# One signal per input tile, an earlier issue of the first weights, and three broadcast transfers behind them

## The edit

The one semaphore of the three input loads becomes three. SyncE's wait before the weights is for token tile 0 alone. VectorE begins with tile 0's statistics when that tile is there, waits for tile 1 and for the meta rows when it comes to them, and does the second half of the next tile's statistics after the centring of the present one. The three broadcasts move down GpSimd's program, behind its memsets and masks, and behind a wait for the first weights (slot0_loaded).

```diff
@@ SyncE
             sp.dma_start(poles[:, 0:3, :], a["poles"]).then_inc(S["poles_loaded"], 16)
-            sp.wait_ge(S["x_loaded"], 16 * (TT + 1))
+            sp.wait_ge(S["x0_loaded"], 16)
@@ ScalarE
-            for t in range(TT):
-                act.dma_start(tokA[:, t, :], a["x"][0, t * P:(t + 1) * P, :]).then_inc(S["x_loaded"], 16)
-            act.dma_start(meta, a["meta_tokens"]).then_inc(S["x_loaded"], 16)
+            act.dma_start(tokA[:, 0, :], a["x"][0, 0:P, :]).then_inc(S["x0_loaded"], 16)
+            act.dma_start(tokA[:, 1, :], a["x"][0, P:SEQ, :]).then_inc(S["x1_loaded"], 16)
+            act.dma_start(meta, a["meta_tokens"]).then_inc(S["meta_loaded"], 16)
@@ VectorE
-            dve.wait_ge(S["x_loaded"], 48)
             tiles0 = [(tokA[:, 0, :], P), (tokA[:, 1, :], P), (meta, META)]
 
-            def stats0(r):
-
+            for r in range(3):
                 x, n = tiles0[r]
-                for c in range(2):
-                    half_stats(r, x, n, c)
+                if r == 0:
+                    dve.wait_ge(S["x0_loaded"], 16)
+                    half_stats(r, x, n, 0)
+                half_stats(r, x, n, 1)
                 variance(r, n, "x")
-
-            stats0(0)
-            for r in range(3):
                 if r < 2:
-                    stats0(r + 1)
+                    dve.wait_ge(S["meta_loaded" if r else "x1_loaded"], 16)
+                    half_stats(r + 1, *tiles0[r + 1], 0)
                 inverse(r, "x", r)
-                x, n = tiles0[r]
                 centred(x, x, n, r).then_inc(S["x_normed"], 1)
@@ GpSimd
-            for c, v in enumerate((a["ln0_g"], a["ln0_b"])):
-                pool.dma_start(bc0[:, c, :], v.partition_broadcast(P)).then_inc(S["bc_rows_loaded"], 16)
-            pool.dma_start(convR[:, 0:2 * D], b_in[C_V:C_I].partition_broadcast(P))\
-                .then_inc(S["bcvo_loaded"], 16)
             G.memset(rowone[:], 1.0).then_inc(S["rowone_ready"], 1)
...
+            pool.wait_ge(S["slot0_loaded"], 16)
+            for c, v in enumerate((a["ln0_g"], a["ln0_b"])):
+                pool.dma_start(bc0[:, c, :], v.partition_broadcast(P)).then_inc(S["bc_rows_loaded"], 16)
+            pool.dma_start(convR[:, 0:2 * D], b_in[C_V:C_I].partition_broadcast(P))\
+                .then_inc(S["bcvo_loaded"], 16)
             pool.wait_ge(*drained("xT", KT - 1))
```

## The program it belongs to

```python
def _layer_norm(x, g, b):
    xf = x.astype(jnp.float32)
    mu = jnp.mean(xf, axis=-1, keepdims=True)
    var = jnp.mean(jnp.square(xf - mu), axis=-1, keepdims=True)
    y = (xf - mu) * lax.rsqrt(var + LN_EPS)
    return (y * g.astype(jnp.float32) + b.astype(jnp.float32)).astype(x.dtype)

h = _layer_norm(jnp.concatenate([meta, x], axis=1), ln0_g, ln0_b)
p = h @ w_in[layer] + b_in[layer]
u_s5, q, k, v, o_pre, i_pre, f_pre, g_s5, g_m = _split_columns(p)
y_s5 = _s5_mixer(u_s5, ...)      # a linear recurrence over the 272 rows
```

## Where the time went without the edit

| what | before |
|---|---|
| median of three executions | 1014.02 us |
| profiled execution: its own time | 1012.52 us |
| profiled execution: span in the trace | 1010.8 us |
| granted TensorE clock, mean over the span | 0.971 |
| busy: TensorE, VectorE, ScalarE, GpSimd | 93%, 50%, 30%, 9% |
| two loads of tokA: issued at 0.93 us and behind it; issue to landing | 4.2 and 5.4 us |
| load of meta rows: issued at 1.86 us; issue to landing | 5.6 us |
| ln0_g, ln0_b broadcasts: issued at 5.36 and 5.92 us; issue to landing | 5.3 and 6.0 us |
| b_in broadcast: issued at 6.45 us; issue to landing | 12.3 us |
| VectorE's first statistics start | 7.51 us |
| TensorE's first projection matmul starts | 19.39 us |

### One profiled run, no edit

The page is one execution under the profiler, slowest core; times in us unless marked ns, Lnnn a source line. Parts: engine busy times, 40 slices in busy tenths (PEclk is TensorE's granted clock), DMA queues, the critical chain, the costliest instruction groups (busy, mean ns, idle before and its releaser), DMA issues.

```text
span 1010.8 us, 12850 instructions
## 1 busy us (share of the span) xinstructions
PE 940.6 (93%) x4986; PEld 648.7 (64%) x4986; DVE 506.0 (50%) x1048; ACT 307.6 (30%) x578; POOL 85.9 (9%) x140
## 2 busy tenths in 40 slices
PE   4999999998994899999969999989978999999996
PEld 3784468867843899999858876764454445444442
DVE  6599998447228555555453445542241333333234
ACT  4412112423011454445333161254142222222212
POOL 5701310000006000000000001000000000000000
PEclk9999999999997899999979999998979999999999
DMA  9622444332333455455422425211148999999971
GB/s 359 250 84 84 176 157 168 113 137 82 127 121 129 136 215 191 167 180 215 187 84 84 165 86 208 84 38 47 61 168 335 416 408 397 398 414 402 411 285 68
DMA packets 22498, 197.98 MB, mean 196 GB/s; under 512 B 2752, under 2 KB 2880, under 8 KB 4656
## 3 DMA queue, kind: packets, MB, share of 16 engines
q1 hardware_dynamic: 16128, 157.45, 40.0%
q0 software_dynamic: 6000, 38.72, 9.7%
q10 hardware_dynamic: 320, 1.11, 0.3%
HBM read 196.22 MB, written 1.05 MB: 195 GB/s over the span
## 4 chain that ended last, share of the span: by engine, by line
PE 72%; DVE 19%; ACT 5%; DMA 2%; issue 1%; ACTq 0%; DVEq 0%
PE bank L441 14%; PE bank L990 11%; PE bank L621 6%; PE bank L622 6%; PE bank L623 6%; PE bank L1014 5%; PE bank L954 4%; PE bank L449 3%; PE bank L808 3%; PE bank L1028 3%; DVE state_region L1646 1%; PE bank L754 1%; DVE split L1769 1%; PE bank L794 1%; DVE state_region L1624 1%; DMA weight_ring<-in_stream 1%
## 5 line engine op out<-in xcount | busy, mean ns | idle before, releaser
L441 PE MATMUL bank<-hT,weight_ring 128*128 128x256 f32 (+1 forms) x768 | 172.8, 387 | 2.8 <-DMA weight_ring<-in_stream 2.8
L441 PEld LDWEIGHTS bank<-hT,weight_ring 128*128 128x128 f32 x768 | 146.9, 192 | 27.7 <-DMA weight_ring<-in_stream 2.9
L621 PE MATMUL bank<-split 128*128 128x256 f32 (+1 forms) x384 | 125.9, 328 | 17.5 <-DVE split L1769 17.5
L622 PE MATMUL bank<-split 128*128 128x256 f32 (+1 forms) x384 | 125.5, 327 | 0.0
L623 PE MATMUL bank<-split 128*128 128x256 f32 (+1 forms) x384 | 125.1, 326 | 0.0
L990 PE MATMUL bank<-weight_ring,gate_region 128*64 128x512 f32 x512 | 114.0, 598 | 0.0
L1769 DVE TENSOR_TENSOR split<-weight_ring,split 128x1024 fp32r<-128x1024 f32 x64 | 77.7, 1256 | 40.9 <-ACT split L1259 33.0
L621 PEld LDWEIGHTS bank<-split 128*128 128x128 f32 x384 | 76.0, 198 | 24.1 <-issue 14.4
L623 PEld LDWEIGHTS bank<-split 128*128 128x128 f32 x384 | 76.0, 198 | 5.2
L622 PEld LDWEIGHTS bank<-split 128*128 128x128 f32 x384 | 76.0, 198 | 5.1
L990 PEld LDWEIGHTS bank<-weight_ring,gate_region 128*64 128x64 f32 x512 | 35.5, 138 | 66.9 <-issue 65.0
(11 more groups left out here) (458 smaller groups left out, 1307.6 us busy)
## 6 DMA issues: line engine op xcount, KB each, us to landing
weight_ring<-in_stream SPq DMA_DIRECT2D x42, 2048.0 KB, 8.0
weight_ring<-in_experts_gu SPq DMA_DIRECT2D x64, 1024.0 KB, 8.3
state_region<-in_experts_dn POOLq DMA_DIRECT2D x32, 1024.0 KB, 7.7
state_region<-in_ln_g POOLq DMA_DIRECT2D x3, 512.0 KB, 5.3
state_region<-in_ln_b POOLq DMA_DIRECT2D x3, 512.0 KB, 6.0
tokA<-in_x ACTq DMA_DIRECT2D x2, 512.0 KB, 4.8
conv_region<-in_b_in POOLq DMA_DIRECT2D x1, 1024.0 KB, 12.3
out<-tokB SPq DMA_DIRECT2D x2, 512.0 KB, 2.7
```

Source lines behind the costliest of these rows:

```text
L441: last = nc.tensor.matmul(o, w[:, k, c0:c0 + P], xT[:, k, n0:n1], start=(k == 0), stop=(k == nk - 1))
L621: nc.tensor.matmul(o, l(HI), r(HI), start=start, stop=False)
L622: nc.tensor.matmul(o, l(HI), r(LO), start=False, stop=False)
```

## Measured

The edit hardly moved the run time (+0.29%).

| what | before | after |
|---|---|---|
| median, 20 executions each | 1013.04 us | 1015.75 us |
| ratio of after to before, 95% interval | | 1.0029 (1.0018 to 1.0039) |
| span of the profiled execution | 1010.8 us | 1014.2 us |
| mean granted TensorE clock | 0.971 | 0.966 |

(Two executions of before that took 1120 and 1932 us are outside the ratio.) By the ratio the kernel became about 2.9 us slower. A gain of 3.4 us had been forecast.

A forecast was written before the change was run, and what follows sets the result against it. The prediction took the first weights to bound the kernel where the change acts; starting TensorE's projection at 15.95 instead of 19.39 us gave 1014.02 - 3.4 = 1010.6 us, moved to 1010.4 for the lower execution of before, range 1007.5 to 1012.8.

The forecast's parts named there:

- A gain of 3.4 us: TensorE's projection start: claimed to move from 19.39 to 15.95 us, a gain of 3.4 us passed on to the recurrence.
- the first weights bound the start: Kernel start: weights issued at 7.51 us take 11.84; issued at 5.1 instead, they land at 12.5 to 13.5 us.
- The 3 us of TensorE's wait: Before TensorE's projection at 19.39 us: ScalarE copies hT from 16.38, so 3 us were put to the weights alone.
- the next wait: Before TensorE's projection: centring ends near 13.4 us, hT starts near 15.5, first tile takes 0.48, projection from about 15.95.
- The moved broadcasts are issued near 13 us and should land by 21: GpSimd's moved broadcasts: claimed issued near 13 us and landed by 21, in time for its four operations.
- end near 31, ahead of the 34.8 us: GpSimd's four operations, 9.7 us long: claimed to end near 31 us, before ScalarE needs state_region at 34.8.
- the rest of the chain shifts whole: From the recurrence to the kernel's end: the 3.4 us gain is kept, 1014.02 to 1010.6 us.
- The way named for the slow side: Broadcasts share engines with 7 MB of weights, land near 31 us; recurrence 3 us later, 1017 us; chance of slower 0.07.

## Review

### Why the prediction was wrong

The main cause of the measured outcome: the two broadcasts of ln0_g and ln0_b were moved to 14 us, where three 2 MB weight chunks are queued ahead on the same DMA engines, so ln0_b lands at 31.21 us instead of about 11.9. GpSimd's four operations, which apply ln0_g and ln0_b to the tokens, therefore end at 40.9 us instead of 30.1. ScalarE may not write the inputs of VectorE's recurrence over the broadcasts before that, and the recurrence starts 2.70 us late. It is shown from three sides. Moving the broadcasts alone, with nothing else changed, made the kernel slower by a factor of 1.0078 (1.0056 to 1.0100). Everything but that move made it faster, 0.9974 (0.9964 to 0.9984). The whole change with the queued weights held back until the broadcasts had landed made it faster as well, 0.9971 (0.9961 to 0.9982); ln0_b then landed 5.9 us after its issue instead of 16.6, and the recurrence started at 44.93 us instead of 50.49.

Point by point:

- That the first weights bound the start, that the broadcasts shared the engines with them, and that the weights would land at 12.5 to 13.5 us: right, 13.45. The 3 us of TensorE's wait that were put to the weights alone were nearer 2.3: from ScalarE's first copy to the projection another 0.70 us go by (15.06 to 15.76), so in the kernel before it could have begun near 17.1 instead of 19.39.
- That hT, the transposed normalised rows from which TensorE projects, would become the next wait, with the meta rows centred near 13.4 us, hT from 15.5 and the projection from 15.95: right and slightly cautious, 13.02, 15.06 and 15.76. The gain at this point is 3.63 us, forecast 3.4. Hardly any of it needed the move of the broadcasts: with these left in place and the rest of the change made, the projection began at 16.18 us, 3.21 us earlier than before, and again it waited for hT.
- "The moved broadcasts are issued near 13 us and should land by 21": this step failed. They were issued at 14.03 and 14.63 us, and landed at 25.0 and 31.2. The 8 us allowed from issue to landing stay near the 5.3 and 6.0 us of before, at a moment with other traffic. From 8 to 12 us of the kernel before, GpSimd's queue had 300 of the 313 packets; from 18 to 25 us of the kernel after it had 155 of 309, and the smaller ones, 3.7 KB against 14.6.
- The four operations "end near 31, ahead of the 34.8 us": the 9.7 us of their length held (31.29 to 40.89 is 9.6), and so did the need at 34.8 (in the kernel before ScalarE's copies start 1.61 us after the last matmul of this projection, which ends at 33.12 us after, so 34.7). The end missed by 10 us with the landing. ScalarE starts 6.2 us later than it could, and 3.5 of gain less 6.2 of new wait is the 2.7 us by which the recurrence is late.
- That the rest of the chain shifts whole: nearly so. 2.70 us late at the recurrence, 3.03 at 187.70 us, 3.4 at the end of the trace, and 2.9 by the timed ratio.
- The way named for the slow side, landing near 31 us, the operations' end at 41 and a recurrence 3 us late, is what happened, with 1017 us forecast for it and 1015.75 measured. It was judged too unlikely, with a chance of 0.07 for a slower kernel: 7 MB at the measured 430 GB/s are 16 us of full engines, known before, and the question was only how they would be shared. The trace of before had an answer to that as well, from 12 to 16 us: 70 packets for each queue, and a third of the bytes for the broadcast with rows of 8 KB against weights with rows of 16 KB.

How they are shared is told in the main by the row length. The two queues moved 153 and 155 packets in the same 7 us, so each got engine time by packet size. With the three queued chunks loaded in rows of 4 KB instead of 16 KB, same bytes, the broadcasts' share from 21 to 24.5 us rose from 18% to 55%, ln0_b landed after 10.0 us, and the kernel took 0.9977 (0.9961 to 0.9993) of the time before. The Trainium skill, page "DMA: Bandwidth & Descriptors", section on queues, rings and completion order, has each DMA engine go round its queues packet by packet; the 153 to 155 here agree, and so do the 70 to 70 before, while one stretch with the short rows, 90 packets against 168 from 25 to 28 us, doesn't. By that rule, applied to the row lengths of 4 and 16 KB, the broadcasts would have had 4 / (4 + 16) = 20% of the bytes, an estimate that could have been made beforehand. A second part of the 16.6 us is not the share: only 3 packets of the broadcasts moved before 18 us, some 4 us after their issue, while with the weights held back 42 moved in the first microsecond. Cutting the rows left that delay as it was.

### What to carry to other kernels

A transfer that is moved behind another one is also moved into the traffic that follows the other: look up what will be queued at its new moment and how long its rows are, and do not carry its landing time over from the old one. Where two queues are full, compare their rows: here the load with rows of 4 KB got about a fifth of the bytes against rows of 16 KB, however urgent it was. Holding the long ones back until the short urgent one had landed mended that (0.9971 of the time before), and so did cutting their rows (0.9977). Ask too whether the move is needed at all: the new signals without it gave 0.9974. And follow a moved load to its last consumer: here a buffer that ScalarE was to write over depended on it, 26 us behind the issue.

### What the runs showed of the hardware

VectorE prepares the tables of the recurrence while GpSimd applies ln0_g and ln0_b to the tokens. In the kernel after GpSimd came later, so VectorE did this free of it, and the two met elsewhere. VectorE's products of 64 columns took 2.25 to 2.36 us for the first, third and fifth of a group of six while GpSimd's four operations ran (before, from 20.6 us), and 0.22 to 0.23 us without them (after, from 19.3 us). The Trainium skill, page "SBUF — State Buffer", section "SBUF: two separate sides", calls the port pair of the two engines an exclusive lock held for a whole instruction; a wait of 2.0 to 2.1 us under a 2.35 us operation agrees. Here it cost nothing, since this preparation is off the path in both kernels. On the path, GpSimd's later mask work now overlaps the recurrence, whose first three steps take 3.03, 3.08 and 3.06 us instead of 2.98 to 2.99.

TensorE's granted clock fell to 0.5, that is 1.2 GHz of 2.4, from about 39 to 48 us in the kernel after; TensorE had been idle from 35.15 us. It cost nothing directly: the 32 copies of ScalarE that bound this stretch took 9.49 us, before 9.50. This table of the kernel after has TensorE's busy time, granted clock, DMA share and GB/s by stretch:

```profile
35.00:37.00 2.00, 0.15 (x4) 1.00 1.10 463
37.00:39.00 2.00, 0.00 (x0) 0.70 1.03 442
39.00:41.00 2.00, 0.00 (x0) 0.50 0.56 238
...
47.00:49.00 2.00, 2.00 (x18) 0.74 0.00 0
```

With the whole change but the queued weights held back until the broadcasts had landed, the clock also fell to 0.5 from 39 us on, in the profiled execution, though the trace shows TensorE busy with its matmuls of 32 rows:

```profile
37.00:39.00 2.00, 2.00 (x15) 0.98 1.04 442
39.00:41.00 2.00, 2.00 (x14) 0.50 0.97 414
...
47.00:49.00 2.00, 2.00 (x6) 0.50 0.00 0
```

There it fell on the projections that follow (6 matmuls in 2 us instead of 10 or 11), and TensorE itself, not the recurrence, was the last to be ready near 184.8 us, where the kernel before stood at 184.67. The same matmuls ran at the full clock before, and also with the new signals alone, so no cause is shown. Later, between about 279 and 533 us, the profiled executions differ by up to 4.2 us over the same work (251.8 to 256.0 us), with granted clocks of 0.66 to 0.81 from 300 to 340 us. The cause of neither is known; they say how far a shift of 3 us at the start can be read off a single execution of this kernel.
